# Interleaving w1 and w3 per k in the expert weights' layout in SBUF

## The diff under test

`w13` of a slot was `[partition, matrix, k, 256]` and becomes `[partition, k, 512]`, with w1 in columns 0 to 255 and w3 in 256 to 511 of each k. The two loads of an expert write to every second piece of 256 floats. The moving operand of `up` becomes one run of 512 floats.

```diff
--- before.py
+++ after.py
@@ -228,7 +228,7 @@
 
         GYF = GY[:, :, :].rearrange("p m t -> p (m t)")
         WCF = WC[:, :, :, :].rearrange("p a k t -> p (a k t)")
-        W13 = [s[:, 0:4096].rearrange("p (two k f) -> p two k f", two=2, k=KD) for s in (SLOT0, SLOT1, WCF, GYF)]
+        W13 = [s[:, 0:4096].rearrange("p (k f) -> p k f", k=KD) for s in (SLOT0, SLOT1, WCF, GYF)]
         W2 = [s.rearrange("p (j d) -> p j d", j=2)
               for s in (SLOT0[:, 4096:6144], SLOT1[:, 4096:6144], WCF[:, 4096:6144], WCF[:, 6144:8192])]
 
@@ -238,7 +238,7 @@
         OUT = [SLOT1[:, D * c:D * (c + 1)] for c in range(NT)]
 
 
-        W13_KEPT = XNF[:, 0:4096].rearrange("p (two k f) -> p two k f", two=2, k=KD)
+        W13_KEPT = XNF[:, 0:4096].rearrange("p (k f) -> p k f", k=KD)
         W2_KEPT = XS[:, :, :]
         FGB = T[:, 0, 4:6, :].rearrange("p a t -> p (a t)")
 
@@ -436,7 +436,8 @@
             def load_w13(e, slot, w13=None):
                 w13 = W13[slot] if w13 is None else w13
                 for half, w in enumerate((exp_w1, exp_w3)):
-                    sp.dma_start(w13[:, half], w[0, e].rearrange("(p k) f -> p k f", k=KD)).then_inc(s_w13[slot], 16)
+                    sp.dma_start(w13[:, :, half * FE:(half + 1) * FE],
+                                 w[0, e].rearrange("(p k) f -> p k f", k=KD)).then_inc(s_w13[slot], 16)
 
 
             sp.wait_ge(s_y, NH + 1)
@@ -1625,8 +1626,7 @@
                 for k in range(KD):
                     for two in range(2):
                         at = two * CAP
-                        out = PS[2 + p][at:at + CAP, :].rearrange("t (two f) -> t two f", two=2)
-                        ins = pe.matmul(out, XGT[p][:, k, at:at + CAP], weights[two][0][:, :, k, :],
+                        ins = pe.matmul(PS[2 + p][at:at + CAP, :], XGT[p][:, k, at:at + CAP], weights[two][0][:, k, :],
                                         start=(k == 0), stop=(k == KD - 1), tile_position=(0, at), skip_group_check=True)
                         if k == KD - 1:
                             ins.then_inc(s_hw, 1)
```

## The computation

```python
h = silu(einsum('td,edf->tef', xt, w1)) * einsum('td,edf->tef', xt, w3)   # w1, w3: 32 x 1024 x 256
h = h * gates[:, :, None]                                                # two nonzero gates a token
y = einsum('tef,efd->td', h, w2)                                         # w2: 32 x 256 x 1024
```

## The kernel as it stood

| | |
|---|---|
| median of 3 runs | 628.88 us (625.66 to 629.26) |
| the profiled execution, its own time | 625.66 us |
| its span in the profile | 623.8 us |
| PE busy, share of the span | 510.0 us, 82% |
| DMA packets, in all | 33150, 144.62 MB |
| of them under 8 KB, so 8 KB or more | 20320, so 12830 |
| first and last matmul of `up` (L1629) | 341.5 and 580.7 us |

### Its profile

How to read it: one execution, slowest core, us unless ns; L and a number is a source line. 1 busy time by engine, 2 the same in 40 slices (tenths; PEclk the granted TensorE clock), 3 DMA queues, 4 the chain that set the end, 5 groups by cost and what they waited for, 6 DMA issues and landing times. The chain is left out here.

```text
span 623.8 us, 6560 instructions
## 1 busy us (share of the span) xinstructions
PE 510.0 (82%) x2320; PEld 297.0 (48%) x2320; DVE 230.2 (37%) x519; ACT 142.7 (23%) x267; POOL 79.3 (13%) x129
## 2 busy tenths in 40 slices
PE   3999999999999997999935995959595959699700
PEld 3788888547888863454533332323232323233200
DVE  2273112295779757523373111111110202011158
ACT  7201025630343644221110010100000000001223
POOL 4100000010032111100002011111111020301114
PEclk9999999999999997999965997979798998879955
DMA  9503030314046152910095899999999999969373
GB/s 290 184 1 136 0 136 0 136 37 137 0 139 204 33 183 75 390 51 27 34 354 205 355 416 424 419 420 415 422 394 419 416 421 411 420 263 361 114 294 137
DMA packets 33150, 144.62 MB, mean 232 GB/s; under 512 B 6489, under 2 KB 6661, under 8 KB 20320
## 3 DMA queue, kind: packets, MB, share of 16 engines
q1 hardware_dynamic: 22264, 100.57, 41.1%
q10 hardware_dynamic: 3888, 28.31, 11.1%
q0 software_dynamic: 6976, 15.44, 7.5%
HBM read 137.49 MB, written 15.10 MB: 245 GB/s over the span
## 5 line engine op out<-in xcount | busy, mean ns | idle before, releaser
L1389 PE MATMUL ps<-XNT,WC 128*128 128x260 f32 x640 | 145.1, 387 | 1.2 <-PE ps L1389 0.6
L1389 PEld LDWEIGHTS ps<-XNT,WC 128*128 128x128 f32 x640 | 121.9, 192 | 23.5 <-issue 4.0
L1629 PE MATMUL ps<-WC,XRC 128*64 128x512 f32 x128 | 64.6, 663 | 0.9 <-DMA GY<-in_exp_w 0.9
L1629 PE MATMUL ps<-GY,XRC 128*64 128x512 f32 x128 | 64.7, 663 | 0.0
L1616 PE MATMUL ps<-IDENT,T 128*128 128x128 f32 x128 | 24.3, 351 | 48.6 <-DMA T<-xn_rows,GIDX 47.3
L1550 PE MATMUL ps<-WC,GY 128*128 128x512 f32 x128 | 58.9, 613 | 0.8 <-DVE GY L1183 0.3
L1629 PE MATMUL ps<-SLOT,XRC 128*64 128x512 f32 x240 | 58.1, 608 | 0.3 <-DMA SLOT<-in_exp_w 0.3
L1293 DVE TENSOR_TENSOR XRC<-ps,XRC 128x256 f32<-128x256 f32 x16 | 6.8, 425 | 110.7 <-ACT XRC L809 110.7
L809 ACT ACTIVATE XRC<-ps 128x256 f32<-128x256 f32 x16 | 6.1, 384 | 175.4 <-PE ps L1629 175.4
L1288 DVE TENSOR_TENSOR XRC<-ps,G 128x512 f32<-128x512 f32 x32 | 20.6, 686 | 65.4 <-PE ps L1616 65.4
L1616 PEld LDWEIGHTS ps<-IDENT,T 128*128 128x128 f32 x128 | 20.4, 206 | 50.3 <-issue 48.5
(11 more groups left out here) (273 smaller groups left out, 592.6 us busy)
## 6 DMA issues: line engine op xcount, KB each, us to landing
SLOT<-in_exp_w SPq DMA_DIRECT2D x32, 1024.0 KB, 18.0
WC<-in_exp_w SPq DMA_DIRECT2D x18, 1024.0 KB, 8.0
GY<-in_exp_w SPq DMA_DIRECT2D x16, 1024.0 KB, 16.0
WC<-in_exp_w ACTq DMA_DIRECT2D x14, 1024.0 KB, 10.2
SLOT<-in_exp_w ACTq DMA_DIRECT2D x13, 1024.0 KB, 10.1
WC<-in_w_in SPq DMA_DIRECT2D x6, 2048.0 KB, 9.0
WC<-in_w_out SPq DMA_DIRECT2D x2, 2048.0 KB, 7.7
X<-in_x_prompt SPq DMA_DIRECT2D x4, 512.0 KB, 5.0
```

What stands on the lines that cost most here:

```text
L1389: ins = pe.matmul(ps[:, 0:HALF], WC[:, j % 2, k, m * P:(m + 1) * P], XNT[:, k, hf * HALF:(hf + 1) * HALF], start=(k == 0), stop=(k == KD - 1))
L1629: ins = pe.matmul(out, XGT[p][:, k, at:at + CAP], weights[two][0][:, :, k, :], start=(k == 0), stop=(k == KD - 1), tile_position=(0, at), ...
```

## On the chip

Slower: a run takes 5.1% more time than it did.

The changed kernel takes 660.63 us (median of 5 runs, 658.98 to 662.78) against 628.88 us (625.66 to 629.63): 31.8 us more, a ratio of 1.051 with a 95% interval of 1.048 to 1.054. The profiled execution's span grew from 623.8 to 656.5 us.

A forecast was written before the change was run, and what follows sets the result against it. The prediction took full DMA engines to bound the expert stage: w1 and w3 loads rise from 136 to 201 us, 65 us more, trimmed to 60 us, on 629 us gives 689 us, range 655 to 718.

The forecast's parts named there:

- the 60 us in the sum: Expert stage: loop loads of w1 and w3 go from 136 to 201 us; 65 us, less a little for first and last pairs.
- No gain on PE: Up-projection matmuls: 608 ns against 592 ns mean is small enough to be the clock; at most 4 us, off the path.
- DMA sets the pace, so nearly all of it lands on the end: Expert stage, 360 to 390 us: engines full at share 1.01 and 420 GB/s, so the 65 us land on the end.
- the price of a run: w1 and w3 loads: about 21 ns a run and 0.036 ns a byte, so 58 ns for 1 KB, 282 GB/s.
- one way to no loss at all: w_in's cost comes from pitched HBM rows, scattered SBUF writes are free: 629 us; chance of within 1% 0.05.
- issue was no new limit: Issue of loads: 0.35 us a load, and w_in loads land 2 MB in 9.0 us, so no added time.

## Looking back

### Why the prediction was right in direction and mechanism, and missed the size

The forecast was 689 us, with 655 to 718 us as the range; measured were 660.6 us. The 31.8 us of loss are about half of the 60 us in the sum. The time lies near the lower end of the range, for which no working was given, so that it fell inside is in part luck.

**The main cause.** The loads of w1 and w3 land in SBUF in runs of 1 KB instead of 8 KB, in a stage whose DMA engines were already full. Full engines moved 364 GB/s in place of 416 GB/s, and the loop's 84.9 MB of weights at these rates are 29 us more. With the short runs alone, and matmuls that read as before, the kernel took 661.8 us beside 627.7 us for the kernel before.

**No gain on PE: right.** The forecast was that one operand of 512 contiguous columns is no faster than two pieces of 256. With that alone changed the kernel took 627.62 us beside 627.66 us, and the matmuls of the up projection had a median of 592 ns either way. The small gap in mean durations between the up and the down projection (608 against 592 ns) wasn't the operand's: with the contiguous operand alone it was still 605 ns.

**DMA sets the pace, so nearly all of it lands on the end: right in the main.** Cutting 24.8 MB of w2 loads from the kernel before brought it from 626.1 to 586.7 us, so it had been waiting for bytes. PE's waits for weights and gathered rows rose by 33.3 us where the span rose by 32.7 us. The sign in the trace was the DMA share, 0.99 to 1.02 in each window of 30 us from 360 to 540 us. It wasn't quite all: over the whole stage the share was 0.97, and 42 us more of packet time made the stage 33 us longer. That PE's waits were named after the gather and not after the weights meant nothing: after the change the gather's part fell from 47.3 to 12.7 us and the weights' rose from 1.2 to 69.1 us.

**The failed step: the price of a run.** The forecast took 95 ns for a 2 KB run from a window that loaded w_in at 135 GB/s and a share of 0.39, 315 ns for 8 KB, and so 21 ns for each further run and 58 ns for 1 KB. Eight of these are 149 ns more than one of 8 KB. With 54 matrices of 128 partitions over 16 engines, 432 for each engine, that is near 65 us. In the records of single packets, 1 KB took a median of 48 ns and a mean of 51 ns after the change, and 8 KB took 309 and 315 ns in the loop before it. Eight for one are then 75 ns more by the medians and 94 ns by the means, 32 or 40 us. Measured were 31.8 us.

The 95 ns were a true mean of the wrong packets. In that window the 2 KB packets had a median of 84 ns and a mean of 93 ns, since the first 64 of the load's 1024 packets had a mean of 172 ns and the rest 87 ns. On full engines, in the kernel whose expert loads had runs of 2 KB, the mean was 88 ns. As the price of a further run is a third of the small difference between four such packets and one of 8 KB, these 7 ns nearly halve it, from 21 to 13 ns. What slows the first packets of a load wasn't tried. That w_in's rows are pitched in HBM doesn't show in the medians: 84 ns there, 87 ns for the expert loads, whose rows are contiguous.

That the medians give just the measured 32 us is in part luck. The packets of the whole stage took 42 us more, near the 40 us of the means, and 9 us of that didn't reach the end. With runs of 2 KB and of 512 bytes the medians give 12 and 53 us, where 18.4 and 60.7 us were measured.

The forecast named one way to no loss at all: that contiguous reads which are only scattered in SBUF cost nothing. The kernel with just that, at 661.8 us, rules it out.

Another explanation, that the forecast's price was right and 30 us of slack in the stage took up half of the loss, is out: with runs of 2 KB it allowed at most 3 us, and 18.4 us were measured.

The Trainium skill bears on the form of this price. Its page "DMA: Bandwidth & Descriptors", section "Why small descriptors are slow (HBM only)", gives as the first of two mechanisms a fixed cost of about three cycles on each packet, beside one cycle for 32 bytes. An estimate by that page's figure is 8 x (32 + 3) cycles against 256 + 3, 8% longer for the eight runs; the traces show 384 ns against 309 ns, 24%. They agree with a fixed cost for each packet, and the measurement decides on the size. The same page's section "Specifications" sets 512 bytes as the least transfer for line rate. The runs here don't agree, and the measurement decides: in the expert stage, as means of windows, the engines moved 416 GB/s before the change, 387 GB/s with the loads of w1 and w3 in runs of 2 KB (397 to 401 where the share was 1.04), 364 GB/s at 1 KB and 331 GB/s at 512 bytes.

**Slower issues of SyncE: not foreseen.** The forecast said that issue was no new limit, at 0.35 us a load. A load's issue rose from a median of 0.36 to 3.3 us. The evidence is against its being the cause, since the engines' share was at 1.02 or more in every window of 25 us from 350 to 550 us, since SyncE in the changed kernel still waited 12 times, 57.9 us in all, for a slot to come free, and since the loss fell to 14.8 us (586.7 to 601.5 us) when 24.8 MB of other loads were taken away while the issues still took 2.7 us. It isn't excluded for a small part.

### What to carry to other kernels

Look at the DMA share of the stage before touching a layout in SBUF: at a share of 1, a load's time is set by the length of its runs as well as by its bytes, and here cutting 8 KB into runs of 2 KB, 1 KB and 512 bytes cost 18, 34 and 61 us of 628 us. Keep the layout that lands in one run and let the matmul read in pieces, since two pieces of 256 floats cost TensorE nothing. Price a packet from records of single packets in a stretch where the engines are full. In a stretch of single loads, the slow first packets of each load raise bytes over share (93 ns a packet in the mean, 84 ns in the median), and a median alone leaves out the slow ones.

### What the runs showed of the hardware

- SyncE's issue of a load of 1 MB into `SLOT0` or `SLOT1` took a median of 0.36 us with 8 KB runs, 1.4 us with 2 KB, 3.3 us (up to 9.6 us) with 1 KB and 4.8 us with 512 bytes, most of them with the DMA engines full.
- The first packets of a load on idle engines are slow: of a w_in load's 1024 packets of 2 KB, the first 64 had a mean of 172 ns and the rest 87 ns.
- 1 KB runs appear as 1 KB packets, but 512-byte runs don't appear as packets of their own: 16 of them are one 8 KB packet, of a median of 445 ns in the loop, against 309 ns for one run of 8 KB. The number of packets on a page thus doesn't always tell the length of runs.
- The gathers on GpSimd's queue landed sooner beside the short runs: a median of 8.2 us from issue to landing, against 12.9 us beside 8 KB runs.
